# Two blocks with routed experts: the ways into the two expert loops are re-laid, and each loop's last block is taken out of it

## What was changed

- The products by the output matrices, and by the attention branch's matrix, are made one token half after the other, and what follows each half (sums, statistics, roots, transposes) is taken half by half.
- The first router takes rows that are normalised but have neither scale nor shift; scale is multiplied into its weights, and the shift's product is added to its bias. The second router takes rows that are not normalised at all; its logits are multiplied by the inverse root afterwards. Logits come with tokens on partitions at once. GpSimd makes the scaled and shifted rows that the gather reads.
- The four best of 32 are found with `max` and `match_replace`; the best group with a maximum and a first-hit rule.
- The first block's picks come from the positions of expert 0, before the table is laid out; the first unit's products come ahead of the table, the loads of further experts behind it.
- The down biases of the second loop are no longer in the sums' first products but in the first scatter, with the gates in `put` and the biases in `y_slot`.
- Each loop runs one turn less; its last block follows it, without the gather, turn and biases of a block to come. The last root is taken by halves.

```diff
+            def half_proj(name, phase, n0, srcT, t, u, fs, ks, last=False):
+
+                landed(phase, n0 + u)
+                w = part(phase, n0 + u, 4, 1024)
+                for k in ks:
+                    kk = 4 * u + k
+                    for f in fs:
+                        i = mm(banks[tiles[name, t, f][0]][:, :], srcT[:, kk, t * P:(t + 1) * P], w[:, k, f * 512:(f + 1) * 512],
+                               start=(kk == 0), stop=(kk == KC - 1))
+                        if kk == KC - 1:
+                            filled(i, (name, t, f))
+                if last:
+                    multiplied(phase, n0 + u, i if kk < KC - 1 else (name, t, fs[-1]))
+
+            def turn_half(name, src, t, g, bank):
+
+                ps = open_tile(pe, (name, t, g), bank=bank)
+                for c in range(4):
+                    i = tp(ps[:, c * P:(c + 1) * P], src[:, t, (4 * g + c) * P:(4 * g + c + 1) * P], ident)
+                filled(i, (name, t, g))
...
-            down_proj("wo1", "a", WOUT0, 2, yT, among=4, before_last=dilated_half)
+            for t in range(TC):
+                for f in range(2):
+                    open_tile(pe, ("wo1", t, f), bank=2 * t + f)
+            half_proj("wo1", "a", WOUT0, yT, 0, 0, (0, 1), range(4))
+            half_proj("wo1", "a", WOUT0, yT, 1, 0, (0, 1), range(4), last=True)
+            pe.wait_ge(*stage("y_ready"))
+            transposes("yT", y_rows, 2, first=2, at=(4, 6))
+            pe.wait_ge(S("yT_ready"), 8)
+            half_proj("wo1", "a", WOUT0, yT, 0, 1, (0, 1), range(4))
 
             pe.wait_ge(*stage("ctxn_ready"))
-            transposes("cT", ctx_rows, 4, among=4)
-            pe.wait_ge(*stage("x1_ready"))
-            transposes("x1T", x_rows, 4, among=4)
-
-            def router(m, srcT, ready, n, w):
+            transposes("cT", ctx_rows, 4, at=(4, 5, 6, 7))
+            for f in range(2):
+                half_proj("wo1", "a", WOUT0, yT, 1, 1, (f,), range(4), last=f == 1)
+
...
+                ps = banks[tiles[m, "logits", t][0]]
+                for g in gs:
+                    for k in range(4 * g, 4 * g + 4):
+                        i = mm(ps[:, 0:E], srcT[:, k, t * P:(t + 1) * P], w[:, k * 32:k * 32 + E], start=(k == 0), stop=(k == KC - 1))
+                if gs[-1] == 1:
+                    filled(i, (m, "logits", t))
...
-                        if m == "m1":
-                            mm(Y[:, :], y_slot[0:CAP, 0:P], y_slot[0:CAP, :], start=True, stop=False, skip_group_check=True)
-                        else:
-                            gateT = route_parts(m)[5]
-                            mm(Y[:, :], gateT[:, t * P:(t + 1) * P], bdn_rows[:, f * 512:(f + 1) * 512],
-                               start=True, stop=False, skip_group_check=True)
-
-            def block_table(m):
+                        mm(Y[:, :], zero_rows(m)[0:CAP, 0:P], zero_rows(m)[0:CAP, :], start=True, stop=False, skip_group_check=True)
...
+                def up(j):
+                    if biased:
+                        both_products(token_chunks, j)
+                    else:
+                        product((G, U)[j // 2], token_chunks, j)
+
+                pe.wait_ge(*stage(f"{m}_chosen"))
+                ps = open_tile(pe, (m, "pos"), bank=3)
+                mm(ps[0:E, 2 * E:2 * E + 1], sel[:, 0:E], ones[:, 0:1], start=True, stop=False)
+                mm(ps[0:E, 2 * E:2 * E + 1], sel[:, E:2 * E], ones[:, 0:1], start=False, stop=True)
+                mm(ps[:, 0:E], before, sel[:, 0:E], start=True, stop=True)
+                mm(ps[:, E:2 * E], ones, sel[:, 0:E], start=True, stop=False)
+                filled(mm(ps[:, E:2 * E], before, sel[:, E:2 * E], start=False, stop=True), (m, "pos"))
+
                 pe.nop().then_inc(S(f"{m}_used"), SLOTS)
                 pe.nop().then_inc(S(f"{m}_put_ps"), 1)
+                pe.wait_ge(S("bank_free0"), uses[0])
+                pe.wait_ge(S(f"{m}_rows_made"), TC)
                 pe.wait_ge(S(f"{m}_pick"), 1)
                 gather()
+
+                pe.wait_ge(*stage(f"{m}_placed"))
+                ps = open_tile(pe, (m, "start"), bank=1)
+                filled(mm(ps[0:E, 0:1], before[0:E, 0:E], nb, start=True, stop=True), (m, "start"))
+                ps = open_tile(pe, (m, "turned"), bank=3)
+                for t in range(TC):
+                    tp(ps[0:E, t * P:(t + 1) * P], posm[:, t * E:(t + 1) * E], ident)
+                    i = tp(ps[0:E, T + t * P:T + (t + 1) * P], gate[:, t * E:(t + 1) * E], ident)
+                filled(i, (m, "turned"))
+
+                pe.wait_ge(S(f"{m}_rows"), 1)
+                turn_gathered()
+                for b in (1, 2):
+                    pe.wait_ge(S(f"bank_free{b}"), uses[b])
                 if biased:
+                    pe.wait_ge(S("ld_moe_bias"), 48)
                     pe.wait_ge(S("m2_expert"), 1)
                     biases()
-                pe.wait_ge(S(f"{m}_rows"), 1)
...
-                with pe.Fori(0, n) as i:
...
-
+                pe.wait_ge(S(f"{m}_xgT"), 1)
+                pe.wait_ge(full[0], 16)
+                up(0)
+
+                pe.wait_ge(*stage(f"{m}_laid"))
+                ps = open_tile(pe, (m, "table"), bank=3)
+                mm(ps[0:1, 2 * TC * NB:2 * TC * NB + NB], C("pidx", E), bsel, start=True, stop=True)
+                mm(ps[0:1, 2 * TC * NB + NB:2 * TC * NB + NB + 1], nb, ones[0:E, 0:1], start=True, stop=True)
+                for t in range(TC):
+                    mm(ps[:, t * NB:(t + 1) * NB], selT[:, t * P:(t + 1) * P], bsel, start=True, stop=False)
+                    mm(ps[:, t * NB:(t + 1) * NB], ones[0:E, :], rnd, start=False, stop=True)
+                    i = mm(ps[:, (TC + t) * NB:(TC + t + 1) * NB], gateT[:, t * P:(t + 1) * P], bsel, start=True, stop=True)
+                filled(i, (m, "table"))
+                for j in (1, 2, 3):
+                    pe.wait_ge(full[j], 16)
+                    up(j)
+                pe.wait_ge(S("bank_free3"), uses[3])
+                pe.wait_ge(*stage(f"{m}_table"))
+                n = pe.value_load(table[0:1, NB2:NB2 + 1], min_val=2, max_val=NB - 1)
+                with pe.Fori(0, n - 1) as i:
                     pe.wait_ge(S(f"{m}_y_slot"), i + 1)
                     pe.wait_ge(S(f"{m}_put"), i + 1)
                     scatter()
                     pe.wait_ge(S(f"{m}_pick"), i + 2)
                     gather()
-
                     pe.wait_ge(S(f"{m}_hid"), i + 2)
-                    for c in range(4):
-                        ins = tp(DN[:, c * P:(c + 1) * P], hid[:, c * P:(c + 1) * P], ident)
-                    ins.then_inc(S(f"{m}_turned"), 1)
+                    turn_hidden()
                     pe.wait_ge(S(f"{m}_rows"), i + 2)
                     turn_gathered()
                     if biased:
@@ -754,21 +777,44 @@
                     for j in (4, 5):
                         pe.wait_ge(full[j], 16 * i + 16)
                         product(DN, hid_chunks, j)
-
                     pe.wait_ge(S(f"{m}_pick_g"), i + 1)
                     pe.wait_ge(S(f"{m}_xgT"), i + 2)
-                    for t in range(TC):
-                        ins = tp(XG[:, t * P:(t + 1) * P], pick_g[:, t, :, :], ident)
-                    ins.then_inc(S(f"{m}_put_ps"), 1)
+                    turn_put()
+                    for j in range(4):
+                        pe.wait_ge(full[j], 16 * i + 32)
+                        up(j)
+                pe.wait_ge(S(f"{m}_y_slot"), n)
+                pe.wait_ge(S(f"{m}_put"), n)
+                scatter()
+                pe.wait_ge(S(f"{m}_pick_g"), n)
+                turn_put()
+                pe.wait_ge(S(f"{m}_hid"), n + 1)
+                turn_hidden()
+                pe.wait_ge(S(f"{m}_hidT"), n)
+                for j in (4, 5):
+                    pe.wait_ge(full[j], 16 * n)
+                    product(DN, hid_chunks, j)
                 pe.wait_ge(S(f"{m}_y_slot"), n + 1)
                 pe.wait_ge(S(f"{m}_put"), n + 1)
                 scatter(last=True)
                 turn[0] += -turn[0] % 8
...
+            for t in range(TC):
+                for g in range(2):
+                    pe.wait_ge(S("n1_ready"), 2 * t + g + 1)
+                    turn_half("nT", n1_rows, t, g, (4, 5, 6, 7)[2 * t + g])
+                if t == 0:
+                    pe.wait_ge(*stage("consts_ready"))
+                    for m, E, bank in (("m1", E1, 2), ("m2", E2, 3)):
+                        ps = open_tile(pe, (m, "const"), bank=bank)
+                        for k in range(KC):
+                            i = mm(ps[:, 0:E], ones, rwsh[:, int(m == "m2"), 32 * k:32 * k + E], start=(k == 0), stop=(k == KC - 1))
+                        filled(i, (m, "const"))
+                open_tile(pe, ("m1", "logits", t), bank=t)
+                for g in range(2):
+                    pe.wait_ge(S("nT_ready"), 2 * t + g + 1)
+                    logits("m1", nT, t, rw1, gs=(g,))
```

(251 more changed lines are left out.)

398 lines of the change are left out of this document (139 added, 259 removed).

## The program it belongs to

```
def first_block(x, ...):                       # 256 tokens, 1024 columns, float32
    h = token_mixer(x, w_in, g_sb, g_dil, w_out, rel_bias)
    x = layer_norm(ALPHA * x + h, ln1_g, ln1_b)
    h = grouped_moe(x, w_router, b_router, w_gate, w_up, w_down)
    x = layer_norm(ALPHA * x + h, ln2_g, ln2_b)
def grouped_moe(t, ...):                       # 16 experts in 4 groups
    probs = softmax(t @ w_router + b_router)
    vals, idx = top_k(probs by group, 2); g_sel = argmax(vals.sum(-1))
    gates = vals_sel / vals_sel.sum()
    y += gate[:, e] * ((silu(t @ w_gate[e]) * (t @ w_up[e])) @ w_down[e])   # every e
# second block, on the 256 tokens of the first and 256 context tokens
    mixer = (sigmoid(g_ret) * (r @ w_branch_ret) + sigmoid(g_mla) * (m @ w_branch_mla)) @ w_out
    x = x + gate_1 * mixer
    h2 = rms_norm(x, norm2_g) * (1 + scale_2) + shift_2
    # 32 experts, the 4 best of each token by h2 @ router_w + router_b, gates a softmax over the 4
    # expert: gate, up = split(h2 @ w_gu + b_gu); clipped SwiGLU; @ w_down + b_down
    out = rms_norm(x + gate_2 * experts(h2), final_norm_g)
```

## Where the time went without the edit

| what | value |
|---|---|
| median of three runs | 2356.64 us (2354.35 to 2359.53) |
| profiled execution, its own time | 2359.47 us |
| its span | 2357.7 us |
| busy: PE, DVE, ACT, POOL | 94%, 20%, 15%, 1% of the span |
| HBM traffic | 713.11 MB, mean 302 GB/s |
| of that in 285 to 320 us (first expert loop) | 429 GB/s |
| of that in 242 to 270 us (first route) | 1 GB/s |

### Profiler output for the unedited kernel

One profiled execution on the slowest core, in us unless ns is written; L12 is line 12 of the kernel. 1 busy time (PEld: TensorE's weight loads), 2 busy tenths in 40 slices (PEclk: granted clock), 3 DMA queues, 4 the chain that ended last, 5 costly groups with the idle time before them and its releaser, 6 DMA issues.

```text
span 2357.7 us, 22827 instructions
## 1 busy us (share of the span) xinstructions
PE 2210.8 (94%) x8961; PEld 920.9 (39%) x8961; DVE 468.7 (20%) x1042; ACT 343.9 (15%) x510; POOL 30.8 (1%) x49
## 2 busy tenths in 40 slices
PE   8988799999998999999999879999999999999997
PEld 6654333322225444445455433333333333333332
DVE  0123311111113301101033232112112112112113
ACT  1321111111111022210113101111111111111111
POOL 1000000000000000000000000000000000000000
PEclk9969699999999999999999969999999999999999
DMA  9485299999998332133330319999999999999994
GB/s 337 164 324 210 109 428 428 428 429 428 428 429 321 107 107 72 49 107 127 127 143 13 146 75 416 428 421 428 428 420 428 427 424 427 428 418 428 426 424 190
DMA packets 88069, 713.11 MB, mean 302 GB/s; under 512 B 6027, under 2 KB 8304, under 8 KB 50752
## 3 DMA queue, kind: packets, MB, share of 16 engines
q1 hardware_dynamic: 86112, 707.20, 72.9%
q0 software_dynamic: 1920, 5.40, 0.7%
HBM read 711.52 MB, written 1.06 MB: 302 GB/s over the span
## 4 chain that ended last, share of the span: by engine, by line
issue 43%; PE 41%; DMA 12%; DVE 3%; ACT 1%; DVEq 0%; POOL 0%; ACTq 0%; POOLq 0%; SPq 0%
PE bank L395 14%; DMA ring<-in_w_up 11%; PE bank L692 7%; PE bank L413 6%; PE bank L383 4%; PE bank L813 1%; PE bank L469 1%; ACT pool L1105 1%; PE bank L672 1%; PE bank L934 1%; DMA ring<-in_ada_w 1%; PE bank L803 1%; PE bank L890 1%; PE bank L883 1%; PE bank L709 1%
## 5 line engine op out<-in xcount | busy, mean ns | idle before, releaser
L692 PE MATMUL bank<-ring,pool 128*64 128x512 f32 x2560 | 590.7, 615 | 21.5 <-DMA ring<-in_w_up 20.6
L702 PE MATMUL bank<-ring,pool 128*64 128x512 f32 x2048 | 448.1, 595 | 0.9 <-DVE pool L1723 0.9
L692 PEld LDWEIGHTS bank<-ring,pool 128*64 128x64 f32 x2560 | 181.5, 141 | 406.5 <-issue 364.6
L395 PE MATMUL bank<-ring,pool 128*128 128x512 f32 (+2 forms) x800 | 334.6, 579 | 5.4 <-DVE pool L1794 3.8
L702 PEld LDWEIGHTS bank<-ring,pool 128*64 128x64 f32 x2048 | 144.6, 137 | 281.9 <-issue 281.9
L395 PEld LDWEIGHTS bank<-ring,pool 128*128 128x128 f32 x800 | 152.7, 191 | 181.8 <-issue 168.0
L413 PE MATMUL bank<-ring,pool 128*128 128x512 f32 x320 | 141.0, 602 | 10.2 <-ACTq L1107 5.0
L1105 ACT ACTIVATE pool<-bank 128x512 f32<-128x512 f32 (+1 forms) x121 | 70.5, 582 | 468.4 <-PE bank L395 174.7
L672 PE MATMUL bank<-pool 128*64 128x512 f32 x400 | 100.3, 624 | 3.0 <-DVE pool L1719 3.0
L1759 DVE TENSOR_SCALAR pool<-bank 128x512 f32<-128x512 f32 x32 | 22.1, 692 | 398.8 <-PE bank L702 398.8
L1770 DVE COPY junk<-bank 128x256 f32<-128x256 f32 x48 | 20.4, 425 | 404.4 <-PE bank L761 404.4
(11 more groups left out here) (324 smaller groups left out, 1275.3 us busy)
## 6 DMA issues: line engine op xcount, KB each, us to landing
ring<-in_exp_w_gu SPq DMA_DIRECT2D x128, 2048.0 KB, 13.9
ring<-in_exp_w_down SPq DMA_DIRECT2D x64, 2048.0 KB, 10.2
ring<-in_w_gate SPq DMA_DIRECT2D x32, 2048.0 KB, 23.6
ring<-in_w_up SPq DMA_DIRECT2D x32, 2048.0 KB, 25.6
ring<-in_w_down SPq DMA_DIRECT2D x32, 2048.0 KB, 21.3
ring<-in_w_in SPq DMA_DIRECT2D x22, 2048.0 KB, 14.5
ring<-in_ada_w SPq DMA_DIRECT2D x12, 2048.0 KB, 11.4
ring<-in_w_out SPq DMA_DIRECT2D x4, 2048.0 KB, 15.7
```

The source lines that it names most:

```text
L395: i = mm(ps[:, 0:width], src[:, k, t * P:(t + 1) * P], w[:, k, 0:width], start=(k == 0), stop=(k == w.shape[1] - 1))
L692: i = mm(dst[half[f], :], chunks[kk], weights[j][:, k, f * 512:(f + 1) * 512], start=(kk == 0), stop=(kk == KC - 1))
L702: i = mm(dst[half[f], :], chunks[2 * j + k], weights[j][:, k, at:at + 512], start=False, stop=(j == 3 and k == 1))
```

## A guess before measuring

Serial routes bound both entries, the weight stream the first expert loop, TensorE (nearly even with the stream) the second. Gains of 17 (first entry), 22 (second entry) and 8 us (last blocks) sum to 47 us: 2310 us, range 2296 to 2328.

## Measured

Run time went down by 1.4%.

The changed kernel takes 2324.11 us (median of four, 2321.22 to 2326.70), the kernel before on the same chip 2357.85 us: ratio 0.9858, 95% interval 0.9841 to 0.9876, 33.7 us or 1.4% less. The profiled execution spans 2322.1 us in place of 2357.7 us.

What follows compares the result with a forecast made beforehand.

Steps and rivals of the forecast that it cites:

- First loop bound by the weight stream, its end moving with the restart: First expert loop: runs at the weight stream's pace, 29.3 us a block; its end moves with when the stream restarts.
- First entry, 21 us at the first product and 17 us at the restart: Entry of the first loop: first expert product some 21 us earlier, less 4 us for later transfers; gain 17 us.
- the exposed path: First entry: serial route left exposed before the first expert product after the change, put at about 24 us.
- The table behind the first unit returns 4 us: First entry: the table, and the transfers behind it, now follow the first product's first unit; 4 us of gain lost.
- Second entry: 20 us behind the last product, 6 us of added work before it, 6 us inside the first block: Second loop's entry: 54 us falls to about 20; added PE work, then slow clock and table, cost 6 each; gain 22.
- Last blocks, 5 and 3 us: Last block of each loop: useless gather, turn and biases go, about 5 us (second), down products 3 us earlier (first).
- The rival: GpSimd's passes hold VectorE, and the later restart starves both loops: Both entries and loops: slow 1024-column passes and later restart eat the entries' gain, 2362 us; held unlikely, slower 0.02.
- the 39 us of the entries: Forecast gain of both loop entries together: 17 us in the first and 22 us in the second.

## Afterwards

### Why the prediction was right in its direction, with a gain 13 us too large

The forecast was 2310 us, 47 us saved; the kernel takes 2324.1 us, 33.7 us less than before, inside the range of 2296 to 2328 but near its upper end. Of the 13 us that are missing some 10 lie between the first entry and the end of the first loop (20 us were forecast, 9.4 came) and 2 in the second loop's last block; the second entry gave 2 us more than forecast. The rest is small differences of the other stages, and 2 us by which the profiled executions lie further apart than the medians.

**The main cause of the gain is the second entry.** From the first product by the attention branch's matrix to the second loop's first expert product it takes 91.1 us in place of 116.6 us, 25.5 us less, and the loop behind it keeps its pace (885.6 us from its second block to its last in both kernels: 1427.57 to 2313.13 us before, 1395.37 to 2280.92 us after), so the end moves with it. With the first block made to wait for the finished table again that way is 10.0 us longer (1.7 us of them come back in the first block); with the products made whole again it is 6.6 us longer. If these two add, some 9 us are left for the shorter route, which no run undid; the traces say what was in it. Before, the down biases' products (7.19 us) stood between the table and the gather, which began 7.0 us behind the table's last product; with the table finished first again, but the biases still moved out, it began 1.8 us behind. And before, the rounds that find the four best ran from 1361.79 to 1368.9 us on VectorE, where `max` and `match_replace` now take 0.2 us each. How the 9 us divide between these is not shown.

- **First loop bound by the weight stream, its end moving with the restart.** Right, and shown by three kernels in which product and restart moved by different amounts. Against the changed kernel, the restart came 2.95 us sooner and the loop's end 2.92 us sooner with the table laid out ahead of the first unit, although the first expert product came 0.8 us later; 3.20 and 3.31 us later with the first block waiting for the table (product 6.9 us later); 5.66 and 5.60 us sooner with the shift's product cut to an eighth (product 4.0 us sooner). With whole products both moved alike, restart by 10.80 and end by 11.07 us. In the kernel before the loop's chain repeats this product behind the transfer's wait of 25.63 us:

```profile
450.22 3.68 PE bank L692 x16
```

- **First entry, 21 us at the first product and 17 us at the restart.** This is the step that failed: 13.0 and 7.6 us. The mechanism stands; the term that was mis-sized is the exposed path, put at 24 us. It is 30.7 us (232.50 to 263.15), and the last product itself ends 1.7 us later. I had not counted the shift's product with both routers' weights, 3.9 us on TensorE between the first half's transposes and its logits. With one of its eight parts left the product came 4.0 us and the restart 5.7 us sooner. The logits took 3.57 us for each half at a granted clock of 0.50. And the first products of the sums (7.19 us, clock 0.50) still ran when the choice was done at 250.98 us; the positions started at 252.88. They stood there before as well, but ended as the choice did (256.6 and 256.7 us); the shorter route uncovered about 2 us of them.
- **The table behind the first unit returns 4 us.** It returned 5.4 us (from first product to first transfer 9.2 us in place of 3.8). Put ahead of that unit again, in the first loop alone, the loop ended 2.9 us sooner: the placement costs, where the stream is the bound.
- **Second entry: 20 us behind the last product, 6 us of added work before it, 6 us inside the first block.** 22.5 us, 5.8 us and 1.6 us. The net of 24 us stands for a forecast of 22; that it came so near is in part luck, as the first term was 2.5 us too small and the last 4.4 us too large.
- **Last blocks, 5 and 3 us.** 2.9 us in the second loop, 2.35 us in the first with only this done on the kernel before. The gather and the biases had in part covered a wait: in the changed kernel TensorE idles 0.96 us for the hidden values and 0.86 us for their transposes, where it had 1.94 and 1.93 us of work. The length of what is removed is only the upper bound.
- **The rival: GpSimd's passes hold VectorE, and the later restart starves both loops.** Its price was summed wrongly: with the 39 us of the entries eaten, the 8 us of the last blocks stay, which is 2349 us, and 2362 us would need 13 us more, which the prediction does not price. Half of the mechanism is there. The hold is real, 4.4 us on two small operations, and the restart does come later behind the product. But the choice that was held ends only 0.5 us behind the sums' products on TensorE: with the passes narrow the first product came no sooner (91.9 against 91.1 us), and with the sums narrow too 4.2 us sooner.

### What to carry to other kernels

Where a loop is bound by a transfer stream, put first in its entry what the next transfer needs, not what the next product needs: here a table ahead of the first unit cost that product 0.8 us and gave the loop 2.9 us. When a route of small operations is shortened, list the small products that the rewrite adds on the same engine, and those that were hidden and come to light, and price them at the clock granted there: one added product of constants took back 4.0 us of the first entry's gain at the first product, and clearing products that had been covered showed about 2 us. And two costs that end together hide each other: taking the held VectorE away alone gave nothing, and with the clearing products narrow as well 4.2 us (the clearing products alone were not tried).

### What the runs showed of the hardware

- A GpSimd `tensor_tensor` over 128x1024 f32 took 2.35 us, and while one ran, VectorE's `tensor_scalar` and two-input `tensor_tensor` on 128x64 in SBUF, issued in that time, took 2.41 us each; with one-column passes they took 0.20 and 0.22 us. `max` on 128x32 (0.20 us) and an operation with one input in PSUM (0.25 us) ran through. In the first entry a `tensor_tensor` on 128x16 issued at 237.62 us, while a pass ran from 237.00 to 239.35 us, took 1.76 us, up to that pass's end. The Trainium skill, SBUF — State Buffer, section "SBUF: two separate sides", has the engine that starts first keep the shared ports for its whole instruction against a VectorE operation with two SBUF inputs or in a two-port mode. The trace agrees for the `tensor_tensor` on 128x16 and for the one on 128x64, both issued behind the start of their pass. For the `tensor_scalar`, which started 0.02 us ahead of its pass while the pass before it still ran, the order stays open, and that it ran in a two-port mode is shown by no run.
- In the second loop the granted clock falls in some blocks and not in others, though TensorE's idle time ahead is the same (0.58 and 0.57 us, ahead of the turn of the gathered rows). Windows of the changed kernel, two blocks' biases and down products (us, busy times by engine, clock, DMA share, GB/s):

```profile
1501.00:1511.70 10.70, 10.70 (x43) 3.13 (x42) 0.69 (x1) 0.00 (x0) 0.00 (x0) 0.84 1.02 433
1472.30:1481.40 9.10, 9.10 (x43) 2.87 (x42) 0.69 (x1) 0.08 (x1) 0.00 (x0) 1.00 1.01 430
```

  The down products take 8.67 us in the first and 7.09 us in the second. In the first the granted clock is 0.51, the 1.2 GHz level, from 1503.0 to 1506.3 us and 1.00 behind it. Such blocks are in every trace, before too: 14 of 32 in the second loop of the changed kernel and of the kernel before, 17 with the products made whole, up to 1.7 us each. So executions of one kernel can differ by some microseconds through their number alone. Nothing here tells what sets them off.
